# Three down products of an MLP block as seven block products each

**Trace summary.** One profiled execution on the slowest core, in us unless ns is written; L12 is line 12 of the kernel. 1 busy time (PEld: TensorE's weight loads), 2 busy tenths in 40 slices (PEclk: granted clock), 3 DMA queues, 4 the chain that ended last, 5 costly groups with the idle time before them and its releaser, 6 DMA issues.

```text
span 1453.4 us, 18730 instructions
## 1 busy us (share of the span) xinstructions
PE 1440.3 (99%) x7061; PEld 1204.6 (83%) x7061; DVE 783.5 (54%) x1306; ACT 611.2 (42%) x960; POOL 358.9 (25%) x361
## 2 busy tenths in 40 slices
PE   9999999999999999999999999999999999999999
PEld 7888888888888888888888888888888888888887
DVE  5648864444443434334478795444446879543432
ACT  5436862234332323233434695343333469533221
POOL 3004521011000000000406785121120678510000
PEclk9999999999999999999999999999999999999999
DMA  5564332323322322322232124223323202322232
GB/s 197 83 127 118 105 109 91 112 87 100 107 95 87 110 92 87 115 87 87 73 117 64 30 60 115 88 87 94 110 73 111 71 30 59 112 92 87 87 103 71
DMA packets 161952, 135.60 MB, mean 93 GB/s; under 512 B 35848, under 2 KB 153872, under 8 KB 161872
## 3 DMA queue, kind: packets, MB, share of 16 engines
q1 hardware_dynamic: 161712, 134.47, 31.1%
q10 hardware_dynamic: 160, 0.07, 0.0%
HBM read 124.23 MB, written 2.92 MB: 87 GB/s over the span
## 4 chain that ended last, share of the span: by engine, by line
PE 93%; DVE 3%; ACT 1%; POOL 1%; issue 1%; DVEq 0%; ACTq 0%; POOLq 0%
PE G L1995 72%; PE G L1977 3%; PE G L2419 3%; PE S L1977 3%; PE T L2086 3%; PE G L2110 2%; PE G L2117 2%; PE G L2207 1%; DVE sq L1572 1%; POOL t L875 1%; PE G L2383 1%; PE G L2161 1%; PE G L2043 1%; ACT w L1076 1%; POOL z L971 0%
## 5 line engine op out<-in xcount | busy, mean ns | idle before, releaser
L1995 PE MATMUL G<-gx,w 128*128 128x512 f32 x2928 | 672.3, 390 | 1.3 <-DVE w L1435 1.3
L1995 PEld LDWEIGHTS G<-gx,w 128*128 128x128 f32 x2928 | 548.6, 188 | 116.8 <-DVE w L1435 2.0
L1435 DVE TENSOR_TENSOR w<-raw,w 128x2048 fp32r<-128x2048 f32 (+3 forms) x109 | 247.9, 2274 | 226.0 <-ACT w L1076 225.8
L1076 ACT ACTIVATE w<-raw 128x2048 fp32r<-128x2048 f32 (+2 forms) x111 | 206.0, 1855 | 142.4 <-PE G L1995 109.6
L1995 PE MATMUL G<-kvb,w 128*128 128x512 f32 x960 | 218.4, 389 | 0.0
L1995 PEld LDWEIGHTS G<-kvb,w 128*128 128x128 f32 x960 | 180.2, 188 | 37.4
L875 POOL TENSOR_TENSOR t<-t,rden 128x512 f32<-128x512 f32 (+2 forms) x128 | 108.9, 852 | 112.9 <-DVE rden L1578 110.9
L917 POOL TENSOR_TENSOR t<-sig 128x512 f32<-128x512 f32 x24 | 35.4, 1473 | 338.1 <-DVE sig L1646 338.1
L1015 POOL TENSOR_TENSOR sumsq_f<-sumsq_f,sq_f 128x512 f32<-128x512 f32 x7 | 9.1, 1300 | 333.4 <-ACT sq_f L1106 333.4
L1709 DVE TENSOR_TENSOR x<-G,x 128x512 f32<-128x512 f32 x48 | 33.1, 689 | 103.2 <-PE G L1995 103.2
L1138 ACT ACTIVATE t<-sq,nm 128x512 f32<-128x512 f32 (+3 forms) x128 | 80.1, 626 | 16.9 <-DVE nm L1572 16.4
(11 more groups left out here) (257 smaller groups left out, 1862.0 us busy)
## 6 DMA issues: line engine op xcount, KB each, us to landing
raw<-in_w_in SPq DMA_DIRECT2D x98, 512.0 KB, 7.6
raw<-in_w_up SPq DMA_DIRECT2D x32, 512.0 KB
raw<-in_w_down SPq DMA_DIRECT2D x32, 512.0 KB
raw<-in_w_out SPq DMA_DIRECT2D x24, 512.0 KB
raw<-in_w_attn_proj SPq DMA_DIRECT2D x8, 512.0 KB
raw<-in_w_fourier_proj SPq DMA_DIRECT2D x8, 512.0 KB
biasb<-bias_rows SPq DMA_DIRECT2D x24, 128.0 KB
xin<-in_x SPq DMA_DIRECT2D x4, 512.0 KB, 6.9
```

Source lines behind the costliest of these rows:

```text
L1076: nc.scalar.activation(high, cut(K.raw[:, j % 2, 0:n]), ACT.Copy).then_inc(K.w_hi, 1)
L1435: nc.vector.tensor_tensor(low, cut(K.raw[:, s, 0:n]), high.bitcast(F32), ALU.subtract).then_inc(K.w_lo, 1)
L1995: mm = nc.tensor.matmul(b[:, :], w(p, k), x(q, k), start=(k == i == 0), stop=(k == kts - 1 and i == len(PASSES) - 1))
```

**Old kernel.**

- median of 3 runs: 1455.17 us (1452.84 to 1455.19)
- profiled execution, its own time: 1455.19 us
- span in its trace: 1453.4 us
- TensorE busy: 1440.3 us (99%)
- VectorE busy: 783.5 us (54%)
- ScalarE busy: 611.2 us (42%)
- GpSimd busy: 358.9 us (25%)
- granted TensorE clock, mean: 0.999

**Task.**

```python
h2 = rms_norm(x, norm_mlp[l])
x = x + jnp.square(jax.nn.relu(h2 @ w_up[l])) @ w_down[l]     # w_up: 1024 x 4096, w_down: 4096 x 1024
```

**Change tried.** In the first three chunks the down product (1024 x 1024 weights by 1024 x 512 hidden values) is cut into 2 x 2 blocks, on the weights by 512 rows and 512 columns, on the hidden values by 512 features and 256 tokens, and done as seven block products with sums and differences of the blocks (a form of Strassen's scheme) where it had eight. A block product is 4 x 4 x 3 = 48 matmuls of 256 columns, done one product at a time over the whole chunk in two halves. VectorE forms five sums of weight blocks (128 x 2048 each) in the two raw buffers and two more, `down_e` and `down_f`; GpSimd forms four combinations of the hidden blocks. Each product's weights are split into high and low parts as before, so a chunk splits 4 + 7 slabs where it split 4 + 4. VectorE adds or subtracts each half product where it belongs: 16 reads of a bank per chunk where there were eight. Three pairs of products share a bank group without a new start: the second product of a pair accumulates on the first after VectorE has read it. The loops over chunks are unrolled. The fourth chunk is done as before.

```diff
+FAST = CHUNKS - 1
+PRODUCTS = 7
+FAST_SLABS = HALF + PRODUCTS
+J_TAIL, G_TAIL, F_TAIL = J_MLP + FAST * FAST_SLABS, G_MLP + FAST * KT, F_MLP + FAST * KT
+B11, B12, DIFF, RIGHT, ALL, LOWER, B21, B22 = range(8)
+OPERAND = (B11, B12, DIFF, RIGHT, B21, LOWER, ALL)
+STARTS = (True, True, True, False, True, False, False)
+LANDS = (((1, 0, 1),), ((1, 1, 1),), ((1, 1, 1),), ((0, 1, -1),), ((0, 0, -1),), ((0, 1, 1),), ((1, 0, -1), (0, 0, 1)))
+READS = 2 * sum(len(to) for to in LANDS)
+PLAIN_LO, TURNED_LO, MIXED_LO, STATE_LOS = (1, 2, 5, 8), (3, 6, 9, 11), (4, 7, 10, 12), 12
+MADE, SUMS = {0: 1, 1: 2, 3: 3, 4: 4, 5: 5}, 5
+DOWN_SLABS = tuple(J_MLP + FAST_SLABS * c + HALF + n for c in range(FAST) for n in range(PRODUCTS))
...
+    K.hc = at("hc", 16, [P, 2, HALF, PRODUCTS, SEQ // 2], F32R)
+    K.stage = at("stage", 0, [P, 2, 8, SEQ // 2], F32)
+    K.down_e = at("down_e", 72, [P, SLAB], F32)
+    K.down_f = at("down_f", 0, [P, SLAB], F32, p0)
...
+def down_raw(K, c, n):
+    first = up_slab(c, 0) % 2
+    return {"a": K.raw[:, 1 - first, :], "c": K.raw[:, first, :], "f": K.down_f[:, :], "e": K.down_e[:, :]}["afcacfe"[n]]
+def product_bank(K, n, b):
+    return ((K.G[2], K.G[3]), (K.G[0], K.G[1]), K.T, K.T, K.S, K.S, K.T)[n][b]
+def reads(n, b):
+    return 2 * sum(len(to) for to in LANDS[:n]) + (b + 1) * len(LANDS[n])
+def last_read(c, n, b, i):
+    earlier = [READS * c + reads(m, b) - len(LANDS[m]) + e + 1 for m in range(PRODUCTS) for e, to in enumerate(LANDS[m])
+               if to[:2] == LANDS[n][i][:2] and (m, e) < (n, i)]
+    before = [READS * (c - 1) + reads(m, b) - len(LANDS[m]) + e + 1 for m in range(PRODUCTS) for e, to in enumerate(LANDS[m])
+              if to[:2] == LANDS[n][i][:2]]
+    return (earlier or before)[-1]
...
+    def down_block(c, p, q, dst, arrived):
+        src = a["w_down"][0][c * D:(c + 1) * D, :].rearrange("(k q p) n -> p k q n", q=2, p=P)[:, :, q, p * SEQ:(p + 1) * SEQ]
+        to = dst.rearrange("p (k n) -> p k n", k=HALF)
+        for k in (0, 2):
+            sp.dma_start(to[:, k:k + 2, :], src[:, k:k + 2, :]).then_inc(arrived, 16)
+    def fast_chunk(c):
+        up(c, 0, 3 if c else 1)
+        up(c, 1, 3 if c else 1)
+        if c:
+            sp.wait_ge(K.w_lo, down_slab(c - 1, 5) + 1 + QA_MORE)
+        down_block(c, 1, 0, K.down_f[:, :], K.f_in)
+        if c:
+            sp.wait_ge(K.w_lo, down_slab(c - 1, 6) + 1 + QA_MORE)
+        down_block(c, 0, 0, K.down_e[:, :], K.e_in)
+        up(c, 2)
+        up(c, 3)
+        sp.wait_ge(K.w_lo, up_slab(c, 2) + 1 + QA_MORE)
+        down_block(c, 1, 1, down_raw(K, c, 2), K.c_in)
+        sp.wait_ge(K.w_lo, down_slab(c, 1) + 1 + QA_MORE)
+        down_block(c, 0, 1, K.down_f[:, :], K.f_in)
...
-    with sp.Fori(0, CHUNKS) as c:
-        for i in range(4):
-            slab(Num(J_MLP + i, (c, 8)), columns(a["w_up"][0], bass.ds(c * D + i * SCOL, SCOL)))
-        for i in range(4):
-            down = a["w_down"][0][bass.ds(c * D, D), :]
-            slab(Num(J_MLP + 4 + i, (c, 8)), columns(down, i * SCOL))
+    up(FAST, 2)
+    up(FAST, 3)
+    for i in range(4):
+        slab(Num(J_TAIL + 4 + i), columns(a["w_down"][0][FAST * D:CHUNKS * D, :], i * SCOL))
...
+    def state_combined(c, i):
+        b, n = K.stage[:, i % 2, :, :], 4 * HALF * c + 4 * i
+        pool.wait_ge(K.h_sq, KT * c + 2 * i + 2)
+        nc.gpsimd.tensor_tensor(b[:, DIFF, :], b[:, B22, :], b[:, B12, :], ALU.subtract).then_inc(K.h_comb, 1)
+        nc.gpsimd.tensor_tensor(b[:, LOWER, :], b[:, B21, :], b[:, B22, :], ALU.add).then_inc(K.h_comb, 1)
+        pool.wait_ge(K.h_comb, n + 1)
+        nc.gpsimd.tensor_tensor(b[:, RIGHT, :], b[:, DIFF, :], b[:, B21, :], ALU.add).then_inc(K.h_comb, 1)
+        pool.wait_ge(K.h_comb, n + 3)
+        nc.gpsimd.tensor_tensor(b[:, ALL, :], b[:, B11, :], b[:, RIGHT, :], ALU.subtract).then_inc(K.h_comb, 1)
+    for c in range(FAST):
+        for i in range(HALF):
+            state_combined(c, i)
...
+    def state_hi(c, i, first, end, scale=1.0):
+        if c:
+            act.wait_ge(K.prod, 2 * PRODUCTS * c)
+        nc.scalar.activation(K.hc[:, 0, i, first:end, :], K.stage[:, i % 2, first:end, :], ACT.Copy,
+                             scale=scale).then_inc(K.h_hi, 1)
+    def state_hi_rest(c, i):
+        act.wait_ge(K.h_sq, KT * c + 2 * i + 2)
+        state_hi(c, i, B21, B22, scale=-1.0)
+        act.wait_ge(K.h_comb, 4 * (HALF * c + i + 1))
+        state_hi(c, i, DIFF, B21)
+    def down_hi(c, n):
+        if n < 2:
+            act.wait_ge(K.tile_full, F_MLP + KT * c + 6 + 2 * n)
+        else:
+            act.wait_ge(K.prod, 2 * (PRODUCTS * c + n - 1))
+        if n in MADE:
+            act.wait_ge(K.w_made, SUMS * c + MADE[n])
+        else:
+            act.wait_ge(K.c_in if n == 2 else K.e_in, 32 * (c + 1))
+        nc.scalar.activation(K.w[:, down_slab(c, n) % 2, 0, :], down_raw(K, c, n), ACT.Copy).then_inc(K.w_hi, 1)
+    def fast_chunk(c):
+        f = F_MLP + KT * c
+        for i in range(4):
+            if i == 0 and c:
+                act.wait_ge(K.prod, 2 * PRODUCTS * c)
+            if i < 3:
+                split(Num(up_slab(c, i + 1)), Num(f + 2 * i))
+            else:
+                down_hi(c, 0)
+            for k in range(2 * i, 2 * i + 2):
+                act.wait_ge(K.tile_out, G_MLP + KT * c + k + 1)
+                if k % 2 == 0 and HALF * c + i >= 2:
+                    act.wait_ge(K.h_lo, STATE_LOS * (c - (i < 2)) + MIXED_LO[(i + 2) % 4])
+                dst = K.stage[:, i % 2, B21:B22 + 1, :] if k % 2 else K.stage[:, i % 2, B11:B12 + 1, :]
+                nc.scalar.activation(dst, K.t[:, k % 3, :].rearrange("p (h c) -> p h c", h=2),
+                                     ACT.Square).then_inc(K.h_sq, 1)
+                if k % 2 == 0:
+                    act.wait_ge(K.h_sq, KT * c + k + 1)
+                    state_hi(c, i, B11, B12 + 1)
+                    if i:
+                        state_hi_rest(c, i - 1)
+        down_hi(c, 1)
+        state_hi_rest(c, 3)
+        for n in range(2, PRODUCTS):
+            down_hi(c, n)
+        act.wait_ge(K.prod, 2 * (PRODUCTS * c + 6))
+        split(Num(up_slab(c + 1, 0)), Num(0))
+    for c in range(FAST):
+        fast_chunk(c)
...
+    def state_lo(c, i, first, end, count):
+        dve.wait_ge(K.h_hi, STATE_LOS * c + count)
+        nc.vector.tensor_tensor(K.hc[:, 1, i, first:end, :], K.stage[:, i % 2, first:end, :],
+                                K.hc[:, 0, i, first:end, :].bitcast(F32), ALU.subtract).then_inc(K.h_lo, 1)
+    def state_lo_rest(c, i):
+        dve.wait_ge(K.h_hi, STATE_LOS * c + TURNED_LO[i])
+        nc.vector.scalar_tensor_tensor(out=K.hc[:, 1, i, B21, :], in0=K.stage[:, i % 2, B21, :], scalar=-1.0,
+                                       in1=K.hc[:, 0, i, B21, :].bitcast(F32), op0=ALU.mult,
+                                       op1=ALU.subtract).then_inc(K.h_lo, 1)
+        state_lo(c, i, DIFF, B21, MIXED_LO[i])
+    def down_sum(c, n, dst, one, two, op):
+        dve.wait_ge(K.w_made, SUMS * c + n - 1) if SUMS * c + n > 1 else None
+        nc.vector.tensor_tensor(dst, one, two, op).then_inc(K.w_made, 1)
+    def down_lo(c, n):
+        j = down_slab(c, n)
+        dve.wait_ge(K.w_hi, j + 1 + QA_MORE)
+        nc.vector.tensor_tensor(K.w[:, j % 2, 1, :], down_raw(K, c, n), K.w[:, j % 2, 0, :].bitcast(F32),
+                                ALU.subtract).then_inc(K.w_lo, 1)
+    def product_in(c, n, b):
+        dve.wait_ge(K.prod, 2 * (PRODUCTS * c + n) + b + 1)
+        for i, (p, half, sign) in enumerate(LANDS[n]):
+            if last_read(c, n, b, i) > 0:
+                dve.wait_ge(K.prod_in, last_read(c, n, b, i))
+            x = K.x[:, HALF * p + 2 * b:HALF * p + 2 * b + 2, half * SEQ // 2:(half + 1) * SEQ // 2]
+            new = product_bank(K, n, b)[:, :].rearrange("p (m c) -> p m c", m=2)
+            if sign > 0:
+                nc.vector.tensor_tensor(x, new, x, ALU.add).then_inc(K.prod_in, 1)
+            else:
+                nc.vector.scalar_tensor_tensor(out=x, in0=new, scalar=-1.0, in1=x, op0=ALU.mult,
+                                               op1=ALU.add).then_inc(K.prod_in, 1)
+    def fast_chunk(c):
+        e, f, first = K.down_e[:, :], K.down_f[:, :], down_raw(K, c, 0)
+        second = down_raw(K, c, 2)
+        for i in range(4):
+            for k in range(2 * i, 2 * i + 2):
+                if KT * c + k >= 3:
+                    dve.wait_ge(K.h_sq, KT * c + k - 2)
+                rectified(k, Num(G_MLP + KT * c + k), Num(F_MLP + KT * c + k))
+                if k % 2 == 0:
+                    state_lo(c, i, B11, B12 + 1, PLAIN_LO[i])
+                    if i:
+                        state_lo_rest(c, i - 1)
+                if k == 6:
+                    dve.wait_ge(K.w_lo, down_slab(c, 0) + 1 + QA_MORE)
+                    down_sum(c, 3, first, e, second, ALU.subtract)
+            if i < 2:
+                split(Num(up_slab(c, i + 2)))
+            if i == 1:
```

(175 more changed lines are left out.)

**Predicted.** TensorE was taken to bound the MLP; 9.6 us saved in matmuls against some 12 us of stalls in three chunks gave about 2 us more than before: 1457 us, range 1447 to 1470.

**After the run.** The edit cost 0.54% of the run time.

| | before | after |
|---|---|---|
| median | 1454.18 us (6 runs, 1452.68 to 1456.22) | 1462.69 us (6 runs, 1459.93 to 1464.13) |
| ratio to before | | 1.0054 (95% interval 1.0044 to 1.0064) |
| span of the profiled execution | 1453.4 us | 1461.0 us |

The kernel became slower by 8.5 us. One thing outside the change blurs single times: between 10 and 20 us of the span the granted clock was 0.83 or 0.84 in three of the six profiled executions in this document (before and after among them) and 1.00 in the other three, whose MLP starts 2.1 to 2.9 us earlier. So the MLP is also compared by its own stretch, from the statistics matmul in the first chunk (`S<-sq,ones`) to the first matmul after the fourth chunk: 377.93 to 716.12 us before, 338.19 us; 378.19 to 724.07 us after, 345.88 us. That is 7.69 us more, and it is the whole difference of the spans (7.6 us).

A forecast was written before the change was run, and what follows sets the result against it.

The forecast's parts named there:

- 12 us of stalls: TensorE waiting for VectorE at two places in the MLP: together some 4 us a chunk, 12 us in three.
- What the seven products save: Down product: 336 matmuls of 256 columns at 0.12 us, 40.3 us against 43.5; gain 3.2 us a chunk, 9.6 in three.
- The first stall: Around the last up tile: product 1's weights ready some 8 us after the up tiles, product 0 takes 5.8; about 2.3 us.
- The second stall: Fourth weight sum waits for a late-issued load; sum, bank read and product 3's low part end about 1.7 us late.
- the load's time: Block for the fourth weight sum: its load, issued only after a split, was taken to land after 7.6 us.

**Why the direction was right and the size was not.**

The main cause: VectorE, which works in order, is later with the operands of the block products than TensorE, and the sums of weight blocks are what makes it late. The seven products of a chunk are numbered 0 to 6. Product 3 may start when VectorE has read a bank of product 2; from product 0's start to the end of that read VectorE took 21.8 us in the second chunk (503.01 to 524.79), and as long in the third, where the three products ahead need 17.3 us of TensorE. Of the 21.8 us it worked 18.2, two weight sums of 2.3 us among them, and waited 3.6: 2.50 us of that for the high part of product 1's weights on ScalarE.

The time from product 0's start to product 4's is 27.94 us in these chunks, where the matmuls need 23.04. With one sum of 2.29 us left out it was 2.28 us shorter; with the same sum done later on VectorE it was 27.78 us in the chunk where the clock stayed up; with all five left out it was 24.0 us, and the kernel took 1450.6 us, 0.31% less than before, where with them it took 1462.7 us.

Of the 4.5 us by which VectorE is late, 0.9 us is work and 3.6 us waiting. The wait for ScalarE stood there without any sums too, 2.50 us in the second chunk, and then only 1.0 us was lost over four products. No run tests whether another order of the same work would do. ScalarE takes up the high part of product 1's weights, by the program's order, only behind the square of the last up tile (507.83 us), though the sum that it reads was made by 497.23 and the last matmul that used its buffer was done at about 503.0. And the 2.50 us in which VectorE waits for it would nearly hold the sum of 2.29 us; but there it would run beside GpSimd's combinations, and what that would cost is not shown.

- The forecast was 1457 us, about 2 us more than before, within 1447 to 1470 us; measured were 1462.69 us, 8.5 more. Direction (given a chance of 0.40) and range held, the range by some luck: of 12 us of stalls forecast in three chunks the 5.1 us ahead of product 3 did not come, while those up to product 1 were 6.2 us longer, and 4.1 us of slow matmuls were not in the forecast, 17.2 us in all.
- What the seven products save was counted as 3.2 us a chunk, from the pace of other 256-column matmuls. Measured: 43.54 less 40.32, 3.22 us.
- The first stall, ahead of product 1, was seen in the right place and sized too small: 2.3 us a chunk forecast; 3.54 us in the second and third chunk, and 4.9 us in the first, where product 0 waits 1.1 us as well. The count put product 1's weights 8 us behind the last up tile; they were there after 9.24 us (503.01 to 512.25). The ReLU that the chain starts from was done 4.24 us behind its tile, where the count had left about 3.2 (8 less 0.63, 1.86 and 2.27). In the first chunk it was done 6.8 us behind (411.73 to 418.49); why VectorE is later there no run tests.
- The second stall, ahead of product 3, did not come in the kernel itself. It rested on a load that lands after 7.6 us, the median for another weight (`in_w_in`) in the kernel before; the two loads of this block landed 3.5 to 4.9 us after their issue, and the sum that needs them started right behind the instruction before it. The step that failed is the load's time. (The 1.7 us forecast for it do not quite follow from their terms: 7.6, 2.27, 0.69 and 2.27 us against two products of 5.76 give 1.3 us with one bank read and 2.0 with two.) With the first wait taken away (by the matmuls that filled it) a wait of only 0.3 us stood there.
- The granted clock was not in the sum at all. Behind the wait TensorE ran at 1.2 GHz for a while and product 1 took 7.12 to 7.15 us instead of 5.76, some 4.1 us in three chunks. Yet it is no cost to add: with the wait filled by other matmuls the clock stayed up and the MLP's stretch of the trace became only 0.5 us shorter, since products 2 and 3 then ran into VectorE. The slow matmuls gave VectorE time to catch up.
- The account closes: 13.11 us of waits and 4.11 us of slow matmuls less 9.66 us saved make 7.56 us; the MLP's stretch of the trace is 7.69 us longer (345.88 against 338.19).

**What to carry to other kernels.**

A saving in matmuls is paid for by the engine that prepares their operands, and the average load of that engine says little: here VectorE went from 54% to 59% busy, and yet from 512.18 to 530.4 us of the second chunk it rested only 0.84 us. Add up what an in-order engine must do from one hand-over to the next, with its waits for other engines, and hold it against the work that the other engine has there; if it is more, moving an instruction may only move the wait, as it did with the sum moved here. And where two delays overlap, as a wait and the slow clock behind it, remove one in an experiment before adding both up.

**What the hardware showed that was not expected.**

The length of an idle time does not by itself decide whether the clock falls. With all sums out, TensorE was idle for 1.76 us and product 1 still took 7.34 us (417.03 to 424.37). With one sum out it was idle for 2.57 us ahead of product 1 in the first chunk and the clock stayed at 1.00. With the sum moved, it was idle for 2.48 us ahead of product 3 in each of the three chunks; the clock fell to 0.50 in two and stayed at 1.00 in the third. The waits of 3.38, 3.38 and 4.65 us ahead of product 1 in the kernel after all brought it down. What decides in between stays open. The windows view of the run with the moved sum, behind that wait in the second chunk and in the third:

```profile
523.80:525.80 2.00, 2.00 (x9) 2.00 (x10) 2.00 (x2) 0.00 (x0) 0.00 (x0) 0.50 0.67 189
...
613.80:615.80 2.00, 1.99 (x16) 2.00 (x17) 2.00 (x2) 0.00 (x0) 0.00 (x0) 1.00 0.67 198
```

GpSimd slows down beside VectorE. The kernel after, timeline of GpSimd, the combinations of 256 columns behind the last up tile of the second chunk:

```profile
508.69 0.73 POOL L1117 TENSOR_TENSOR stage<-stage 128x256 f32<-128x256 f32 x1
...
510.18 2.65 POOL L1121 TENSOR_TENSOR stage<-stage 128x256 f32<-128x256 f32 x1
```

The first line's ran while VectorE waited (507.25 to 509.75). The last met VectorE's low part (509.75 to 512.25) and ended 0.58 us behind it, after 2.65 us; that low part took 2.50 us where others took 2.28. ScalarE had to wait for that last line until 512.87 us, and VectorE in turn for ScalarE, the 0.84 us that it rested. The page "SBUF — State Buffer" of the Trainium skill, section "SBUF: two separate sides", says that VectorE with two SBUF inputs and GpSimd share a pair of ports that one holds for a whole instruction while the other blocks; the 2.65 us agree with it.
